# Twenty column tiles of an input product made in pairs by one level of Strassen's scheme

## The edit

Twenty of the 21 `z` tiles are taken in ten pairs, and the 2,112 tokens in three groups of two times 352. A pair and a group are a block: the two column tiles, the two halves of the 1,024 inputs and the two halves of the group make a 2 x 2 by 2 x 2 product, and seven products of four matmuls each replace eight. There are 30 blocks, group by group, so that each pair's weights are loaded three times (1 MB a block). GpSimd makes the five weight sums of a block (128 x 512 elements each) and the five token sums of a group (128 x 1,408 each), two of the latter in place in `hT`, which VectorE undoes after the group. ScalarE copies three of the products, VectorE adds and subtracts the others. The 21st tile is made as before, last. Five banks go round among the products. The steps of `recurrence` move to fixed places in the row of 210 products, copies of the sample tokens come from `st` instead of from PSUM, and the load of the next phase's weights (`pw.load`, whose buffers hold sums until then) moves from the 13th tile to the end of the last block.

```diff
+        SH_TOK, NPAIR = 352, 10
+        TGROUPS = [(1408, SH_TOK), (0, SH_TOK), (704, SH_TOK)]
+        NBLK = len(TGROUPS) * NPAIR
+        NPROD = 7 * NBLK
+        HK = KD // 2
...
+        wg = p.sb("wg", [P, 2, KD, 2 * P])
+        wt = wg[:, :, :, 0:P]
+        st = p.sb("st", [P, 2, 2, 2 * SH_TOK + 1])
...
+        PRODUCTS = range(7)
+        M1, M7, M6, M5, M2, M3, M4 = PRODUCTS
...
+        def weights(s):
+            a11, a12 = wg[:, s, 0:HK, 0:P], wg[:, s, HK:KD, 0:P]
+            a21, a22 = wg[:, s, 0:HK, P:2 * P], wg[:, s, HK:KD, P:2 * P]
+            return a11, a12, a21, a22
+        def tokens(g):
+            t0, h = TGROUPS[g]
+            ta, tb = slice(t0, t0 + h), slice(t0 + h, t0 + 2 * h)
+            return hT[:, 0:HK, ta], hT[:, 0:HK, tb], hT[:, HK:KD, ta], hT[:, HK:KD, tb]
+        def bank_free(eng, x):
+            if x < 5:
+                eng.wait_ge(freed[x], FIRST)
+                return
+            w, m = divmod(x - 5, 7)
+            if m in (M1, M5, M2):
+                eng.wait_ge(mc_a, 3 * w + {M1: 1, M5: 2, M2: 3}[m])
+            if m != M1:
+                eng.wait_ge(c_v, 8 * w + {M7: 1, M6: 2, M5: 3, M2: 4, M3: 6, M4: 8}[m])
+        AT = {28: (15, 1), 30: (16, 0), 32: (16, 1), 36: (16, 3), 40: (17, 1), 44: (17, 3), 48: (18, 1)}
+        AT.update({64 + 3 * k: (21 + k // 5, k % 5) for k in range(37)})
...
             def _(sp):
...
+                for w in range(NBLK):
+                    s, (t0, h) = w % 2, TGROUPS[w // NPAIR]
+                    sp.wait_ge(m_pe, 7 * (w + 1))
+                    if w + 2 < NBLK:
+                        load_pair(w + 2)
...
+                    sp.wait_ge(c_v, 8 * (w + 1))
+                    first = 0 if t0 == 0 else 1
+                    for a, (_, n, _) in enumerate(pair_of(w)):
+                        sp.dma_start(zT[n, :, t0 + first:t0 + 1 + 2 * h], st[:, s, a, first:]).then_inc(stored[s], 16)
+                sp.wait_ge(sh_out, 32)
+                sp.wait_ge(lora_pe, 1)
+                sp.wait_ge(ex_r, NPAIR)
+                pw.load(sp, A)
+                sp.wait_ge(one_out, 5)
+                sp.dma_start(zT[ztiles[-1][1], :, 1:TT + 1], st_flat[:, 1:TT + 1]).then_inc(one_st, 16)
...
             def _(pe):
...
+                def strassen(x):
+                    w, m = divmod(x, 7)
+                    g, s = w // NPAIR, w % 2
+                    h = TGROUPS[g][1]
+                    a11, a12, a21, a22 = weights(s)
+                    b11, b12, b21, b22 = tokens(g)
+                    if m == M1:
+                        pe.wait_ge(zw_in[s], loaded(w))
+                    if m in (M1, M7, M6, M5, M2):
+                        pe.wait_ge(ws_s, 5 * w + {M1: 1, M5: 2, M7: 3, M2: 4, M6: 5}[m])
+                    if w % NPAIR == 0 and m in (M1, M7, M6, M3, M4):
+                        pe.wait_ge(h_s, 5 * g + {M1: 1, M7: 2, M6: 3, M3: 4, M4: 5}[m])
+                    bank_free(pe, x)
+                    lhs, rhs = {M1: (a53, b53), M7: (a12, b52), M6: (a21, b51), M5: (a51, b22), M2: (a52, b11), M3: (a11, b12), M4: (a22, b21)}[m]
+                    for q in range(HK):
+                        last = mm(acc[x % 5][:, 0:h], lhs[:, q], rhs[:, q], start=(q == 0), stop=(q == HK - 1))
+                    last.then_inc(m_pe, 1)
...
+                for x in range(NPROD):
+                    strassen(x)
...
+                    if x in AT:
+                        recurrence(*AT[x])
...
             def _(g):
...
+                def weight_sums(w):
+                    a11, a12, a21, a22 = weights(w % 2)
+                    g.wait_ge(zw_in[w % 2], loaded(w))
+                    if w:
+                        g.wait_ge(m_pe, 7 * (w - 1) + M1 + 1)
+                    gt(a53, a11, a22, ALU.add).then_inc(ws_s, 1)
+                    if w:
+                        g.wait_ge(m_pe, 7 * (w - 1) + M5 + 1)
+                    gt(a51, a11, a12, ALU.add).then_inc(ws_s, 1)
+                    g.wait_ge(ws_s, 5 * w + 2)
+                    gt(a12, a12, a22, ALU.subtract).then_inc(ws_s, 1)
+                    if w:
+                        g.wait_ge(m_pe, 7 * (w - 1) + M2 + 1)
+                    gt(a52, a21, a22, ALU.add).then_inc(ws_s, 1)
+                    g.wait_ge(ws_s, 5 * w + 4)
+                    gt(a21, a21, a11, ALU.subtract).then_inc(ws_s, 1)
+                def token_sums(k):
+                    b11, b12, b21, b22 = tokens(k)
+                    for m, dst, x, y in ((M1, b53, b11, b22), (M7, b52, b21, b22), (M6, b51, b11, b12)):
+                        if k:
+                            g.wait_ge(m_pe, 7 * (NPAIR * k - 1) + m + 1)
+                        gt(dst, x, y, ALU.add).then_inc(h_s, 1)
+                def token_differences(k):
+                    b11, b12, b21, b22 = tokens(k)
+                    g.wait_ge(h_s, 5 * k + 3)
+                    gt(b12, b12, b22, ALU.subtract).then_inc(h_s, 1)
+                    gt(b21, b21, b11, ALU.subtract).then_inc(h_s, 1)
...
+                token_sums(0)
+                lru_stores(range(3))
+                weight_sums(0)
+                for c in range(5):
+                    g.wait_ge(prod[c], FIRST)
+                token_differences(0)
+                weight_sums(1)
+                lru_stores((3,))
                 g.memset(tiny8[:, 0:1], 1e-12)
                 g.memset(tiny8[:, 1:2], GN_EPS).then_inc(tiny_set, 1)
+                weight_sums(2)
                 g.wait_ge(l_stored, 64)
...
                     g.dma_start(prow8[k:k + (12 if k == 0 else 1 if k == MUL_ else 4)], rows_of(src)).then_inc(tab_in, 16)
+                weight_sums(3)
...
                 for q in range(4):
                     g.dma_start(S0n[:, q], A["state_rwkv_S"][0, :, 2 * q:2 * q + 2].rearrange("b e i j -> (e i) b j")).then_inc(tab_in, 16)
...
+                weight_sums(4)
+                for w in range(5, NBLK):
+                    if w % NPAIR == 0:
+                        token_sums(w // NPAIR)
+                    weight_sums(w)
+                    if w % NPAIR == 0:
+                        token_differences(w // NPAIR)
...
             def _(v):
...
+                def combine(x):
...
+                    if m == M7:
+                        tt(c11, src, mc, ALU.add).then_inc(c_v, 1)
+                    if m == M6:
+                        tt(c22, src, mc, ALU.add).then_inc(c_v, 1)
+                    if m == M5:
...
+                        tt(c11, c11, src, ALU.subtract).then_inc(c_v, 1)
+                    if m == M2:
...
+                        tt(c22, c22, src, ALU.subtract).then_inc(c_v, 1)
+                    if m == M3:
+                        tt(c12, c12, src, ALU.add).then_inc(c_v, 1)
...
+                        tt(c22, c22, src, ALU.add).then_inc(c_v, 1)
+                    if m == M4:
+                        tt(c21, c21, src, ALU.add).then_inc(c_v, 1)
...
+                        tt(c11, c11, src, ALU.add).then_inc(c_v, 1)
+                def restore(k):
+                    b11, b12, b21, b22 = tokens(k)
+                    v.wait_ge(m_pe, 7 * NPAIR * (k + 1))
+                    tt(b12, b12, b22, ALU.add).then_inc(back, 1)
+                    tt(b21, b21, b11, ALU.add).then_inc(back, 1)
...
+                for x in range(NPROD):
+                    combine(x)
+                    if x == 6:
+                        recur(3)
+                    if x in AT:
+                        recurrence(*AT[x])
+                    if x % (7 * NPAIR) == 7 and x > 7:
+                        restore(x // (7 * NPAIR) - 1)
+                restore(len(TGROUPS) - 1)
```

More of the change, by code:

```diff
@@ L132, in trunk_phase @@
         CWD, NR, NO, NSH = 4, 40, 36, 13
+        SH_TOK, NPAIR = 352, 10
[3 more added lines that the diff above has]
+        HK = KD // 2
         tiles = [t for n in range(4) for t in (("x", n, n * P), ("g", n, AG0 + n * P))]
         tiles += [("z", n, n * P) for n in range(8, 25)] + [("z", n, CG0 + (n - 25) * P) for n in range(25, 29)]
[L135 to L138, removed]
+        FIRST = 8
+        ztiles, ltiles = tiles[FIRST:], tiles[:FIRST]
+        wg = p.sb("wg", [P, 2, KD, 2 * P])
+        wt = wg[:, :, :, 0:P]
+        st = p.sb("st", [P, 2, 2, 2 * SH_TOK + 1])
+        st_flat = st[:].rearrange("p s a t -> p (s a t)")
+        wz_flat, wuq_flat = pw.wz[:].rearrange("p k c -> p (k c)"), pw.wuq[:].rearrange("p k c -> p (k c)")
+        spare_a, spare_b = pw.cos2[:].rearrange("p n c -> p (n c)"), pw.sin2[:].rearrange("p n c -> p (n c)")
+        sum_of = lambda t, k: t[:, k * HK * SH_TOK:(k + 1) * HK * SH_TOK].rearrange("p (q t) -> p q t", q=HK)
+        b51, b52, b53 = sum_of(wz_flat, 0), sum_of(wz_flat, 1), sum_of(wuq_flat, 0)
+        four = lambda t: t.rearrange("p (q c) -> p q c", q=HK)
+        a51, a52, a53 = four(pw.wukv[:, 0:512]), four(pw.wukv[:, 512:1024]), four(wz_flat[:, 2816:3328])
+        mc = spare_b[:, 0:SH_TOK]
         acc = [p.ps(f"acc{i}", [P, W]) for i in range(5)]
@@ L154, in trunk_phase @@
```

(214 more changed lines are left out.)

11 lines of the change are left out of this document (4 added, 7 removed).

## The program it belongs to

```python
def mixer_layer(x, pos, lru_h0, conv_buf, rw_S0, rw_prev, p, attend):
    h = rms_norm(x, p['norm_g'])
    z = h @ p['w_in']                       # [tokens, 1024] @ [1024, 7200]
    a_x, a_g, b_s, b_g, c_q, c_kv, c_pe, c_g, gate_logits = jnp.split(z, IN_SPLITS, axis=-1)
    ...
    b_y, rw_S = rwkv7_mix(b_s, rw_prev, rw_S0, p)
    o_b = b_y * jax.nn.silu(b_g)
    ...
    o_c = attend(q, ckv, c_pe) * jax.nn.silu(c_g)
```

## Baseline

| | |
|---|---|
| three timed runs | 4068.77, 4073.92, 4074.19 us (median 4073.92) |
| profiled execution, span from first to last instruction | 4071.3 us (its own device time is not listed apart) |
| mean granted TensorE clock | 0.974 |
| busy share of the span | TensorE 94%, VectorE 48%, ScalarE 29%, GpSimd 9% |
| the input product of the trunk (L287) | 2,320 matmul instructions, 835.9 us busy, from 26.2 to 933.4 us |
| stores of the 21 tiles to `zT` | 1056.5 KB each |

### Profiler output for the unedited kernel

One profiled execution on the slowest core, in us unless ns is written; L12 is line 12 of the kernel. 1 busy time (PEld: TensorE's weight loads), 2 busy tenths in 40 slices (PEclk: granted clock), 3 DMA queues, 4 the chain that ended last, 5 costly groups with the idle time before them and its releaser, 6 DMA issues. The chain is left out here.

```text
span 4071.3 us, 75706 instructions
## 1 busy us (share of the span) xinstructions
PE 3824.0 (94%) x30591; PEld 2680.3 (66%) x30591; DVE 1942.1 (48%) x3673; ACT 1200.3 (29%) x2616; POOL 349.3 (9%) x551
## 2 busy tenths in 40 slices
PE   8999999999979999889996899888799999999999
PEld 4555555555646666656664887778687886886774
DVE  4432001214656666556555777776443343442441
ACT  3431000003545555445553444443110110110110
POOL 1001000000000000055440011110000000000000
PEclk9999999999989999989997999999899999999999
DMA  3112311112351120022111111110333223223221
GB/s 109 32 37 78 102 48 59 53 52 65 112 132 32 32 63 27 19 72 62 48 45 43 31 44 37 39 38 25 117 119 124 83 78 119 78 89 111 65 75 36
DMA packets 260526, 267.72 MB, mean 66 GB/s; under 512 B 61291, under 2 KB 230089, under 8 KB 254038
## 3 DMA queue, kind: packets, MB, share of 16 engines
q1 hardware_dynamic: 238262, 215.58, 17.7%
q0 software_dynamic: 17168, 45.74, 3.4%
q10 hardware_dynamic: 4752, 1.57, 0.2%
HBM read 197.34 MB, written 65.49 MB: 65 GB/s over the span
## 5 line engine op out<-in xcount | busy, mean ns | idle before, releaser
L287 PE MATMUL z_acc<-hT,z_wt 128*128 128x424 f32 (+1 forms) x2320 | 835.9, 520 | 0.0
L287 PEld LDWEIGHTS z_acc<-hT,z_wt 128*128 128x128 f32 x2320 | 439.5, 191 | 375.2 <-issue 373.8
L3008 PE MATMUL m_op<-m_o,m_wg 128*128 128x256 f32 (+1 forms) x1536 | 365.3, 386 | 0.0
L3008 PEld LDWEIGHTS m_op<-m_o,m_wg 128*128 128x128 f32 x1536 | 291.8, 190 | 49.9
L1331 PE MATMUL a_S<-a_kh,a_qh 96*128 96x512 f32 (+3 forms) x640 | 290.4, 538 | 13.2 <-DMA a_kh<-kT 13.2
L1732 PE MATMUL s_kn<-s_wuk,s_ckT 128*128 128x512 f32 x528 | 282.3, 616 | 0.0
L2993 PE MATMUL m_gp<-hT,m_wg 128*128 128x256 f32 (+1 forms) x1056 | 251.4, 389 | 15.0 <-DMA m_wg<-in_w_in 15.0
L1446 DVE TENSOR_REDUCE a_mx<-a_S 128x1 f32<-128x512 f32 (+3 forms) x320 | 192.3, 607 | 120.2 <-PE a_S L1331 74.2
L2993 PE MATMUL m_acc<-hT,m_ws 128*128 128x256 f32 (+1 forms) x1056 | 249.3, 386 | 0.0
L2993 PEld LDWEIGHTS m_gp<-hT,m_wg 128*128 128x128 f32 x1056 | 201.9, 191 | 52.0 <-DMA m_wg<-in_w_in 15.2
L3024 PE MATMUL m_acc<-m_wo,m_macc 128*128 128x512 f32 (+1 forms) x544 | 234.3, 592 | 0.0
(11 more groups left out here) (558 smaller groups left out, 6034.6 us busy)
## 6 DMA issues: line engine op xcount, KB each, us to landing
m_wg<-in_w_in SPq DMA_DIRECT2D x48, 1024.0 KB
zT<-z_st SPq DMA_DIRECT2D x21, 1056.5 KB, 5.7
s_ck<-in_cache_ckv SPq DMA_DIRECT2D x256, 64.0 KB, 1.8
z_wt<-in_w_in SPq DMA_DIRECT2D x29, 512.0 KB, 4.1
r_raw<-zT SPq DMA_DIRECT2D x48, 256.5 KB, 3.3
m_wg<-in_w_oa SPq DMA_DIRECT2D x16, 512.0 KB, 6.4
m_wg<-in_w_ob SPq DMA_DIRECT2D x16, 512.0 KB, 6.4
m_wg<-in_w_oc SPq DMA_DIRECT2D x16, 512.0 KB, 6.3
```

Source lines behind the costliest of these rows:

```text
L287: last = nc.tensor.matmul(acc[c][:, 0:tn], wt[:, u, k], hT[:, k, t0:t0 + tn], start=(k == 0), stop=(k == KD - 1))
L3008: last = mm(op_[u % 2][:, 0:h], wg[:, s, KD + q, col * P:(col + 1) * P], o[:, k, q, half * h:(half + 1) * h], start=(q == 0), stop=(q == 3))
```

## A guess before measuring

TensorE was taken to bound the trunk. From 4074 us, 70 came off for fewer columns, 8 went back for narrow matmuls and 8 for entry stalls: 4020 us, 4000 to 4048 in 8 of 10 cases.

## On the chip

The edit saved 1.3% of the run time.

The kernel takes 4019.41 us (median of four runs, 4011.34 to 4022.92) against 4074.06 before: a ratio of 0.9865, 95% interval 0.9853 to 0.9878, or 50 to 60 us less. 4020 was predicted, in a range from 4000 to 4048.

The account below looks back on a forecast made before the run.

Parts of the forecast that it names:

- Gross gain 70 us: Trunk's input product on TensorE: 1,600 instructions taking 561 us become 1,680 of 352 columns taking 491 us at the same rate.
- Narrow matmuls cost a little more, 8 us back: TensorE's 352-column matmuls in the trunk: 5 ns extra each, 8 us in all.
- The sums are off the path: GpSimd's sums in the trunk: five weight sums take 6.4 us of a 16.4 us block, ready before their products.
- The entry costs 8 us: Start of the blocks: ScalarE and VectorE still finish the last gate tile, GpSimd issues table loads; 8 us of stalls.
- The table loads by GpSimd: At the start of the blocks: 22 loads between the first weight sums, about 1.1 us each, counted among 8 us of stalls.
- The next stage's weights load under the last tile: End of the trunk: loading those weights late fits under the last tile's 28 us.
- The strongest way to a slower kernel: GpSimd's sums three times as long beside VectorE: stretch 730 us instead of 561, time about 4,240 us; slower given 0.05.
- two terms of 8 us: Taken off the trunk's gain: 8 us for dearer narrow matmuls, 8 us for stalls where the blocks begin.

## Afterwards

### Why the prediction was right, and which of its terms were not

The time came out as predicted, 4019.4 us against 4020, for the reason given: TensorE is the limit of this stretch, and seven products of 352 columns are less work for it than eight. The main cause of the 55 us is those columns: they are 70.9 us less work for TensorE, of which 15.2 were lost again at two stalls. With one product of every block made twice, and all else of the change left in, the kernel took 4092.3 us, 72.9 more than with the change and more than the kernel before. In the stretch from the first product to the next stage, which is free of what the later stages vary by, the repeated products cost 64.6 us, again more than the whole gain; they are 71.0 us of work, of which 6.3 filled time lost at the stalls.

Point by point:

- "Gross gain 70 us." From start to start a matmul instruction took 0.355 us at 422 columns before and 0.296 at 352 after; 1,600 of the one and 1,680 of the other differ by 70.9 us. Right, though the prediction's 0.351 us was a little low: it divided 100 us by all 285 instructions counted in them, small ones of another kind and those cut by the edges among them; at 0.355 us there are 282.
- "Narrow matmuls cost a little more, 8 us back." Wrong. Both widths cost 0.840 ns a column, so this term is nothing. It was scaled from the busy sum of a later stage's matmuls of 256 columns, and busy sums hold overlaps: those of the 1,680 instructions come to 527 us, some 6 of them by the lower clock behind the stalls, where from start to start at full clock they are 497.
- "The sums are off the path." Right as to TensorE's own waits: none of them was for GpSimd. Wrong in what the sums do to VectorE. In the kernel before, a VectorE operation of 768 elements with both inputs in SBUF took 0.95 us; under GpSimd's token sum it took 3.93. Through that, VectorE freed a bank late, and TensorE lost 6.3 us at the first change of token group, which the prediction does not have, and part of what it lost at the entry. With all sums but those of the first block and the first token group cut to four elements, which leaves most of the summing out, VectorE's operations took 0.95 us again, the second stall was gone and 5.7 us of the first; the stretch up to the next stage was 8.8 us shorter, and the kernel took 4007.5 us. That stall needs both, the sums and VectorE's long operations beside them: moving these operations away, with the sums left whole, removed it too.
- "The entry costs 8 us." The size was right, 8.9 us, and part of the reason: ScalarE and VectorE do come late from the last gate tile, and with sums of four elements beside them that costs 3.2 us. The other 5.7 came from the sums again. The table loads by GpSimd, which the prediction put beside them, held up nothing: they took 0.5 us each and began at 345.9 us, behind the stall.
- "The next stage's weights load under the last tile." Right: the gap of 6.3 us ahead of the next stage is as long as before.
- The strongest way to a slower kernel, GpSimd becoming the pace with sums three times as long, did not come about. Single sums of 512 elements did take up to 3.4 us beside VectorE, but their means were 1.28 to 1.42, and GpSimd was busy for 35 to 53 of 100 us.

So two terms of 8 us were taken off, and what was lost is 8.9 and 6.3 us. One term was nothing and one was left out, and they nearly cancel; the total is better than its parts. Runs of the changed kernel also spread over 11.6 us, and the stages behind the trunk took 3130 to 3142 us in five traces though no edit touches them, so that to be off by only 0.6 us is luck.

With the first combinations moved ahead of the gate tile's arithmetic and the recurrence's long steps moved behind the change of group, the second stall was gone and the stretch from the first product to the last tile 8.7 us shorter (539.0 against 547.7 us), at 4013.5 us. At the entry 3.0 us of idle time remained, again behind VectorE operations that ran beside weight sums.

### What to carry to other kernels

Where TensorE is busy all the time and its neighbours are nearly idle, one level of Strassen can pay: here it took an eighth off the product's 567.8 us and kept 55 us of the 71, with the sums on an engine with time to spare and ready a product or two ahead. An engine that is off the path can still slow the one that frees TensorE's buffers: look not only at whether the sums arrive in time, but at what runs beside them on VectorE, and keep its long operations out of those moments. Price matmuls from start to start in a stretch with nothing between them, not by busy sums. And weigh an edit in the stretch where it acts: the untouched stages of this kernel vary by more than a stall costs.

### What the runs showed of the hardware

In these traces VectorE and GpSimd hold each other up where a VectorE operation has both inputs in SBUF and GpSimd's sum reads SBUF. At the change of group they take turns. GpSimd's first sum there took its usual 3.16 us, from 472.74 to 475.90 us:

```profile
472.74 3.16 POOL L668 TENSOR_TENSOR pw_wz<-hT 128x1408 f32<-128x1408 f32 x1
```

VectorE's operation of 768 elements, begun at 472.79, ended 0.8 us behind it, after 3.93 us instead of 0.95. GpSimd's second sum took 3.88 us instead of 3.16 and ended at 479.7; VectorE's operation of 64 elements, begun at 476.75, ended at 479.8, after 3.07 us instead of 0.29. GpSimd's sum of 512 elements took up to 3.4 us instead of 1.27 beside long VectorE operations. VectorE's combinations, which take one input from PSUM, stayed at 0.51 to 0.53 us throughout. The Trainium skill, "SBUF — State Buffer", section "Who interferes with whom", says that a "DVE instruction with two SBUF inputs contends with a GpSimd instruction that reads SBUF", and its section "SBUF: two separate sides" that the one that starts first keeps the shared ports for its whole instruction while the other waits. The trace agrees, with the numbers above.

TensorE's granted clock fell behind each of the change's two stalls (a mean of 0.66 from 320 to 330 us and 0.81 from 480 to 490; the product behind the second stall took 4.8 us where 2.4 are due, the lower of its two levels, 1.2 GHz instead of 2.4), and in another kernel with no idle time at all. Not every stall did that: with the first products made twice, 3.5 us without work at the entry left the clock at 1.00 from 320 to 330 us, while 3.3 us at the change of group brought 0.83 from 500 to 510. Windows of the kernel with the small sums:

```profile
540.00:550.00 10.00, 10.00 (x143) 7.52 (x143) 2.68 (x6) 1.23 (x3) 0.41 (x2) 0.96 0.26 71
550.00:560.00 10.00, 10.00 (x33) 6.34 (x32) 0.53 (x1) 0.46 (x1) 0.21 (x1) 0.70 0.33 110
```

TensorE is busy for all of both stretches; what it did just before the fall was a run of 128 matmuls of 16 columns, 4.4 us long. It cost that kernel some 3 us (10 us at a clock of 0.70). The kernel with the moved steps shows 0.83 at the same run of matmuls; the kernel before, the change and the kernel with products made twice, which have it too, show 1.00. No run shows why.
